# Attention that begins nine units after its projections, with transpositions between scores and products, in a transformer layer on eight cores

### What does this kernel compute?

```python
n = rms_norm(h, g_mix)
q, k, v, z, g = split(n @ w_in)                 # 1024, 1024, 1024, 2048, 2048 columns
q, k = rope_partial(q), rope_partial(k)         # 8 heads x 2 maps x 64
p = softmax(where(block_causal, q k^T / 8))     # two maps per head
a = (p[map 0] - lam * p[map 1]) @ v             # per head, 128 wide
a = rms_norm(a, g_subln) * (1 - lam_init)
sgo = spatial_gate(gelu(z))                     # u * (W_s norm(v) + b), windows of 128
g_a, g_s = sigmoid(split(g))
h = h + (g_a * (a @ w_branch_attn) + g_s * (sgo @ w_branch_sg)) @ w_out
h = h + cross_attention(rms_norm(h), rms_norm(mem))
h = h + relu(rms_norm(h) @ w_ff1) ** 2 @ w_ff2
return rms_norm(h, g_final)
```

### Which lines change?

The attention flag of a group and the loads that hang on it are set nine iterations of the loop after the group's last store. The attention step yields once more, between its scores and the products of the step before ("mid"). Where the other stream says that a transposition is next ("itemT"), the transposition is emitted at that point, and the unit behind it follows the products in the same iteration. A head's closing transposition goes to such a point too, if no other is due, and takes no unit's place any more. The loads of small constants move to the first unit and the work on them from unit 22 to unit 36.

```diff
@@ p1_body
                     if pn == 5 and j == 1:
                         table_load(g + 1)
+                    if pn == 0 and u + 2 < 8:
+                        yield "itemT"
+                        T_(u + 2)
                     yield "item"
-                    if pn == 0 and u + 2 < 8:
-                        T_(u + 2)
-                        yield "item"
                     hook(g)
...
-            flags["p1"] = g + 1
-            kv_pump()
+            def go():
+                flags["p1"] = g + 1
+                kv_pump()
+
+            later(9, go)
@@ post_body
                 for b in range(4):
+                    t = tail_t.get(b)
                     for cg in range(2):
                         unit(s2[cg], b, cg)
-                        yield "item"
-                    t = tail_t.get(b)
+                        yield "itemT" if cg == 1 and t is not None else "item"
                     if t is not None:
                         t()
                         yield "item"
...
-                yield "item"
+                yield "itemT" if b == 1 else "item"
             free_panel()
@@ finalize
                 done["heads"] += 1
-                return True
-
-            for n, f in (..., (4, f7), (6, f8)):
+
+            for n, f in (..., (4, f7)):
                 later(n, f)
+            mids.append((now["it"] + 6, f8))
@@ att_stream
+                            yield "mid"
                             if prev is not None:
                                 pv(prev)
@@ hooks
+        def first_unit():
+            unstage(1)
+            small()
+
-        hooks = {1: lambda: unstage(1), ...
+        hooks = {1: first_unit, ...
-                 20: small, 22: lam_prep, ...
+                 36: lam_prep, ...
@@ the loop
+        def run_mid(force_=False):
+            if mids and (force_ or mids[0][0] <= now["it"]):
+                mids.pop(0)[1]()
+                return True
+            return False
+
         while a_live or b_live:
             now["it"] += 1
             a_did = False
             if a_live and not solo:
                 flags["dense"] = False
                 z = next(A_, None)
+                if z == "mid":
+                    if next_t:
+                        next(B_)
+                        next_t = False
+                    else:
+                        run_mid()
+                    z = next(A_, None)
                 if z is None:
                     a_live = False
                     flags["tail"] = True
                 a_did = z == "item"
             flags["dense"] = solo or not a_did
-            if run_tasks() and a_did:
-                continue
+            run_tasks()
+            if not a_did and not solo:
+                run_mid()
             while b_live:
                 z = next(B_, None)
+                next_t = z == "itemT"
```

More of the change, by code:

```diff
@@ L1126, in f8 @@
                 done["heads"] += 1
-                return True
-            for n, f in ((1, f1), (1, f2), (1, f3), (2, f4), (2, f5), (2, f6), (3, f6b), (4, f7), (6, f8)):
+            for n, f in ((1, f1), (1, f2), (1, f3), (2, f4), (2, f5), (2, f6), (3, f6b), (4, f7)):
                 later(n, f)
+            mids.append((now["it"] + 6, f8))
         done = {"heads": 0}
+        mids = []
         def att_stream():
@@ L1302, in unstage @@
                 staged.pop(n)()
-        hooks = {1: lambda: unstage(1), 2: lambda: allow(3), 4: rotary, 7: lambda: table_load(0),
+        def first_unit():
+            unstage(1)
+            small()
+        hooks = {1: first_unit, 2: lambda: allow(3), 4: rotary, 7: lambda: table_load(0),
                  10: lambda: unstage(2), 11: lambda: allow(4), 17: lambda: unstage(3), 18: lambda: allow(5),
-                 20: small, 22: lam_prep, 24: lambda: unstage(4), 25: lambda: allow(6), 32: lambda: unstage(5)}
+                 36: lam_prep, 24: lambda: unstage(4), 25: lambda: allow(6), 32: lambda: unstage(5)}
         hst = {"n": 0}
@@ L1349, in build_program @@
         B_ = b_stream()
-        a_live, b_live, solo = True, True, False
+        a_live, b_live, solo, next_t = True, True, False, False
+        def run_mid(force_=False):
[3 more added lines that the diff above has]
+            return False
         while a_live or b_live:
@@ L1375, in build_program @@
         run_tasks(True)
-        assert not tasks and done["heads"] == 64 and not cast_list and not hooks and not staged
+        assert not tasks and not mids and done["heads"] == 64 and not cast_list and not hooks and not staged
         P.out_keys = [("dma", "yout")]
```

### Where does the old version spend its time?

One profiled execution on the slowest core, in us unless ns is written; L12 is line 12 of the kernel. 1 busy time (PEld: TensorE's weight loads), 2 busy tenths in 40 slices (PEclk: granted clock), 3 DMA queues, 4 the chain that ended last, 5 costly groups with the idle time before them and its releaser, 6 DMA issues.

```text
span 4989.6 us, 98502 instructions; the slowest of 8 cores (4943.2 to 4989.6 us)
## 1 busy us (share of the span) xinstructions
PE 4443.8 (89%) x35704; PEld 2358.3 (47%) x35704; DVE 2004.8 (40%) x3502; ACT 2652.6 (53%) x3776; POOL 260.4 (5%) x362
## 2 busy tenths in 40 slices
PE   6558696797797899999999999999999999999999
PEld 2224343454444455545545554554555455455444
DVE  4645544444333244234334323433432343343353
ACT  2315454465565656556655755665675465566221
POOL 0000000011110000000000000000000000000000
PEclk8779898898998999999999999999999999999999
DMA  8676767968845543453453345345334533543544
GB/s 245 180 155 157 159 150 157 185 148 178 173 133 158 161 126 105 130 168 115 125 166 122 113 132 167 114 127 166 120 115 134 159 113 115 168 127 99 175 134 132
DMA packets 520878, 724.42 MB, mean 145 GB/s; under 512 B 23321, under 2 KB 385177, under 8 KB 517786
## 3 DMA queue, kind: packets, MB, share of 16 engines
q1 hardware_dynamic: 508986, 678.27, 45.2%
q0 software_dynamic: 11424, 39.85, 6.4%
HBM read 671.23 MB, written 126.48 MB: 160 GB/s over the span
## 4 chain that ended last, share of the span: by engine, by line
PE 71%; DVE 7%; ACT 6%; issue 6%; SPq 5%; DMA 5%; DVEq 0%; POOL 0%; ACTq 0%; POOLq 0%
PE ps L360 70%; SPq L357 5%; ACT PT L367 5%; DMA y<-h 1%; DVE T L370 1%; DMA nTd<-G 1%; DVE o L370 1%; DVE h L370 1%; DVE sm L578 1%; DVE sm L577 1%; DVE t L370 1%; DMA Qd<-mergedT 0%; DVE nb L381 0%; ACT U L367 0%; PE ps L364 0%
## 5 line engine op out<-in xcount | busy, mean ns | idle before, releaser
L367 ACT ACTIVATE PT<-ps 128x1024 bf16<-128x1024 f32 (+3 forms) x2304 | 2058.1, 953 | 978.9 <-PE ps L360 974.8
L360 PE MATMUL ps<-Vc,PT 128*128 128x129 bf16 x16896 | 1185.4, 222 | 27.2 <-POOL PT L370 11.8
L360 PEld LDWEIGHTS ps<-Vc,PT 128*128 128x128 bf16 x16896 | 974.5, 98 | 442.9 <-issue 433.2
L360 PE MATMUL ps<-QTh,Kc 64*128 64x512 bf16 (+3 forms) x4608 | 706.6, 368 | 189.6 <-ACT PT L367 104.6
L360 PE MATMUL ps<-wp,G 128*128 128x512 bf16 x3072 | 728.4, 390 | 150.5 <-DVE G L385 137.4
L360 PE MATMUL ps<-nT,wp 128*128 128x512 bf16 (+2 forms) x4480 | 833.3, 341 | 18.9 <-DMA nT<-nTd 15.0
L360 PEld LDWEIGHTS ps<-nT,wp 128*128 128x128 bf16 x4480 | 391.0, 99 | 373.2 <-issue 24.2
L360 PEld LDWEIGHTS ps<-wp,G 128*128 128x128 bf16 x3072 | 296.4, 100 | 487.5 <-issue 188.0
L360 PEld LDWEIGHTS ps<-QTh,Kc 64*128 64x128 bf16 x4608 | 164.7, 94 | 653.4 <-issue 625.7
L360 PE MATMUL ps<-G,wp 128*128 128x512 bf16 x1536 | 372.9, 391 | 61.4 <-DVE T L370 15.1
L370 DVE TENSOR_TENSOR h<-ps,h 128x512 f32<-128x512 f32 x256 | 176.7, 690 | 565.4 <-PE ps L360 564.2
(11 more groups left out here) (99 smaller groups left out, 2683.0 us busy)
## 6 DMA issues: line engine op xcount, KB each, us to landing
wp<-wb_ff SPq DMA_DIRECT2D x128, 1024.0 KB, 6.0
wp<-wb_in SPq DMA_DIRECT2D x106, 1024.0 KB, 8.4
Vc<-Vs SPq DMA_DIRECT2D x288, 258.0 KB, 3.1
Kc<-Kt SPq DMA_DIRECT2D x288, 256.0 KB, 3.8
h<-xp SPq DMA_DIRECT2D x96, 512.0 KB, 6.6
Vs<-SV SPq DMA_DIRECT2D x16, 1032.0 KB, 17.8
wb_ff<-w_ff POOLq DMA_DIRECT2D x16, 1024.0 KB, 19.6
wp<-wb_ba SPq DMA_DIRECT2D x16, 1024.0 KB, 5.4
```

The lines of the kernel that those rows point to most:

```text
L360: P.op("pe", lambda e: e.matmul(out, lhsT, rhs, start=start, stop=stop, skip_group_check=True), reads=rd, writes=wr)
L367: P.op("act", lambda e: e.activation(out=out, in_=in_, func=func, **kw), reads=rd, writes=wr)
```

### What were the times without the change?

| | |
|---|---|
| time, median of 3 | 4999.06 us (4983.32 to 5086.08) |
| the profiled execution's own time | 4991.44 us |
| its span (slowest core) | 4989.6 us; cores 4943.2 to 4989.6 |
| TensorE matmul busy | 4443.8 us (89%) |
| ScalarE busy | 2652.6 us (53%) |
| VectorE busy | 2004.8 us (40%) |
| DMA | mean 145 GB/s |

### What was expected?

TensorE was taken to bound the kernel nearly everywhere, busy 89% of the span. Gains of 105 us against losses of 130 us were summed to about +20 us: 5015 us, range 4915 to 5110 us.

### What happened to the run time?

Run time went up by 2.5%.

The changed kernel is slower: the ratio of its time to the time before is 1.0246 (95% interval 1.0206 to 1.0286). Its undisturbed executions took 5111 to 5116 us, those of before 4983 to 4999 us; the medians of all executions, 5188.6 and 5042.57 us, also hold some in which one die or both ran at a lower clock, and the ratio leaves those out. The forecast was 5015 us, with a range of 4915 to 5110 us.

The account below looks back on a forecast made before the run.

Parts of the forecast that it names:

- the likeliest case: Whole kernel: about 20 us slower; chance of a time within 2% of before 0.70.
- Waits in shared iterations: TensorE waits for bank 4, 0.4 us in some 190 places, and 1 us at 49 norm starts; together perhaps 80 us lost.
- The late normalised block of the projections: In the projections the normalisation (1.29 us) is forced just before its transposition; no separate size given.
- Steps of attention left alone: Some 150 of 1152 attention steps run alone at ScalarE's 2 x 0.953 us, about 0.25 us each lost, 40 us.
- the last head's end: At the end of attention, the last head's end costs 10 us.
- Less waiting for exponentials because transpositions lose their steps: TensorE waits 104.9 us in all for exponentials; perhaps 60 us of that goes.
- The late start: At turns between projection groups, K and Q loads leave the sync queue's way; only first turns gain, about 35 us.
- the constants: Small constants moved earlier gain 10 us more.
- That TensorE would still wait at the turns between groups for transposed blocks (`G`): At the turns, the next group's third transposition still waits for a store behind the Q stores; no separate size given.
- The strongest way to a slower end: VectorE's queue delays most transpositions by 1.5 us, not 0.4, and attention alone is longer: 5130 us; slower by over 2% 0.19.

### Why was the prediction wrong?

The direction was right (a small loss was forecast as the likeliest case), the size was not: a loss of about 20 us was forecast and 125 us were measured between the profiled spans (4989.6 to 5114.8 us).

A unit is one piece of the other stream's work, mostly eight matmuls of 1.89 us together; a step is one step of attention, 1.73 us of TensorE's work.

**The main cause.** A block transposition that shares its iteration with a unit saves a step of the loop but hardly any time, and the step of attention that had gone with it is run later without a partner. In the stages with norms, a block of two units and a transposition takes 8.95 us after the change, with two steps of attention in it; before it took 8.95 to 8.99 us with three. The freed steps stand at the end: 137 steps of attention run alone, in 282 us, 2.06 us each. Two runs show that it is the sharing. With everything else left as changed but block transpositions back on steps of their own, the kernel took 0.9895 of the time before. With the transpositions left between scores and products but no unit in that iteration, it took 0.9972, and a block took 9.04 us with its three steps. The changed kernel takes 1.0246.

**The parts of the change.** In profiled spans, added one after the other: the late start and the constants alone take the kernel from 4989.6 to 4976.8 us, the heads' ends between scores and products from there to 4932.0 us, and the block transpositions from there to 5114.8 us. The first gains 13 us, which is within the noise, the second 45 us, the third loses 183 us. So sharing an iteration need not be a loss. In an iteration read on the trace, a head's end waits 0.41 us for bank 4, its copy of 0.42 us starts at once, and no unit waits behind it; and the 64 steps that heads' ends set free leave only some 50 us of attention alone, against 282 us with the blocks' steps as well. Which of the two counts for more was not tried.

**Why the block is not shorter.** TensorE waits 0.41 us for the eviction of the unit before the transposition, and 1.31 us for the transposition's copy, which stands behind the statistics on VectorE. Both waits are for PSUM bank 4, which units and transpositions share in turn; a kernel with a second bank for them was not tried. Together they are 1.72 us, as much as the step that was taken out. When only the statistics were issued one iteration later, the block fell to 7.67 us and the profiled span to 5064.6 us. The Trainium skill ("TensorE: Matmul & The Clock Gate", "Architectural detail: the array is 16× 32×32, not 1× 128×128") states that VectorE takes its instructions strictly in order. The trace agrees: the copy starts 2 us after the transposition, behind two statistics passes of 0.69 us and two small operations. Even that shorter block loses: 7.67 us and a step alone of 2.06 us are 9.73 us against 8.95 us. In the projections another wait appears that the blocks with norms do not have: the normalised block itself is late, and TensorE waited 3.4 to 3.5 us for it three times in a row (553 to 571 us). In all that wait is 36.8 us there, and 5.0 us with block transpositions on steps of their own. An estimate from the rows of the blocks with norms: a block with no wait at all would be 7.67 less 0.41 us, and with the step alone 9.32 us, still more than before.

**Where the sum failed, term by term.**
- *Waits in shared iterations, forecast at 80 us.* This is the mis-sized term. The single waits were well sized (0.4 us forecast and 0.41 us seen; 1 us forecast behind a norm and 1.31 us seen), but the prediction's own counts (190 places at 0.4 us and 49 at 1 us) already make 125 us before the projections, and it wrote 80. Measured: idle time before transpositions 45.7 to 191 us, before the unit behind them 5.1 to 58.9 us, together 199 us more. Some 60 us of that came already with the late start; against the kernel that differs only in having block transpositions on steps of their own (89.8 and 5.7 us) it is 154 us. The late normalised block of the projections, named but given no count or price, is 32 us of these.
- *Steps of attention left alone, forecast at 150 and 40 us with 10 us for the last head's end.* The mechanism and the count were right: 137 steps, at 2.06 us in place of 1.73 us of TensorE's work, which is 45 us, and 8.3 us of waiting for the last head's result.
- *Less waiting for exponentials because transpositions lose their steps, forecast at 60 us.* A gain came with the heads' ends only (45 us less span) and not with the blocks. The wait itself fell from 104.9 to 67.6 us, and 30 us of what is left belong to the steps alone. The waits are sums of idle time, though, and were traded: with no unit in the iteration of a transposition, 92 us more of waiting before transpositions went with 57 us less for exponentials, and the time was the same as with the late start alone.
- *The late start, forecast at 35 us, and the constants, 10 us.* The wait for K chunks fell by more, 62 us, but the late start and the constants alone gave a ratio of 0.9973 (0.9945 to 1.0002): at most about 27 us, and perhaps nothing. About 60 us of the 65 us that went there came back as waits of transpositions (46 to 81 us) and of the units behind them (5 to 29 us). Why these grew was not tried, and stays open.
- That TensorE would still wait at the turns between groups for transposed blocks (`G`) was right: that wait stayed at 130 us (137 us before).

**The strongest way to a slower end** in the prediction (VectorE's queue delaying transpositions by 1.5 us in place of 0.4, attention longer alone; 5130 us) was near what happened. It named VectorE's queue and the steps alone, though the delay in the blocks with norms fell on the unit behind the transposition (1.31 us) and the attention left alone was no longer than forecast (137 steps against 150). That the two together leave nothing for the saved step was not seen, because gains and waits were summed over the whole kernel instead of comparing one block with its successor.

What remains open: how the loss divides among the stages. Between the changed kernel and the one with no unit beside a transposition lie 130 us of span. Estimates from the rows: the blocks with norms make about 80 us (some 42 blocks at 8.95 + 2.06 less 9.04 us); the softmax blocks, at 8.00 us after and 9.53 us with a step more, some 15 us (28 blocks at 0.5 us); the late normalised block in the projections about 32 us. That comes near 130 us. But the heads' ends share an iteration in only one of the two kernels, and if they gain by it, as much loss more is still to be found. The 32.5 us of added busy time on TensorE were not traced to a line either.

### What carries over to other kernels?

Where two instruction streams are interleaved, compare the time of one repeating block, with everything that it carries, before and after: a step saved is worth something only if the block gets shorter by more than the work it drops costs elsewhere. A short piece of work beside a partner that has slack may already be nearly free: a step of attention alone took 2.06 us, and with a transposition of 0.6 us in its iteration it took about 2.4 us (the block's 8.99 us less two iterations of 3.28 us with a unit). What a freed step costs later depends on whether units are left to run beside it. As far as these runs show, a tile that goes through a shared bank belongs where a full stretch of other TensorE work stands both before it and behind it, and its copy should not queue behind statistics on the same engine.

### What did the runs show of the hardware?

- Attention alone runs at 2.06 us a step with ScalarE busy 0.89 of the time, a little above its two exponentials (2 x 0.95 us); TensorE, with 1.73 us of work, was busy 0.85 of the time, and its granted clock was 0.95 to 0.97 of full speed from 4600 to 4800 us, the upper of its two levels for nearly all of that stretch.
- A copy of 128x1024 bf16 elements out of PSUM took 0.69 us on VectorE, as long as an addition of 128x512 f32 elements out of PSUM.
- A sum of TensorE's waits is not time: with the late start 65 us of waiting for K loads went, and no more than about 27 us of time did.
